# HGRN output products interleaved, chunk by chunk, with the tiles of the value projection

## What was changed

The output products are called one chunk at a time, and after each chunk comes one tile of the value group. ScalarE's copies are put in the same order. The matmuls, their sizes and their operands are the same.

```diff
-            def hgrn_out(l):
+            def hgrn_out(l, c):
                 pe.wait_ge(s["hq_in"], l + 1)
                 pe.wait_ge(s["hst"], l + 1)
-                for c in range(NC):
-                    for o in range(2):
+                for o in range(2):
...
                 project(l, G_BF, 0, 4)
-                hgrn_out(l)
-                project(l, G_BV, 0, 4)
+                for c in range(NC):
+                    hgrn_out(l, c)
+                    project(l, G_BV, c, c + 1)
                 projected(pe, l, (G_BF, G_BV))
...
                         release(act.activation(v[:, o], t[:, 0:P].rearrange("p (a n) -> p a n", a=2), ACT.Copy),
                                 (l, "ho", c, o))
-                copies(l, G_BV, 0, 4)
+                    copies(l, G_BV, c, c + 1)
                 act.wait_ge(s["conv_m"], l + 1)
```

More of the change, by code:

```diff
@@ L854, in hgrn_updates @@
                     filled(last, (l, "hu", j))
-            def hgrn_out(l):
+            def hgrn_out(l, c):
                 pe.wait_ge(s["hq_in"], l + 1)
                 pe.wait_ge(s["hst"], l + 1)
-                for c in range(NC):
-                    for o in range(2):
[L861 to L872, removed]
+                for o in range(2):
+                    t = take(pe, (l, "ho", c, o))
+                    for hp in range(2):
+                        h = 2 * hp + o
+                        last = pe.matmul(t[:, hp * HD:(hp + 1) * HD], A[:, h, c * P:(c + 1) * P],
+                                         Pn[:, c, CI + h * HD:CI + (h + 1) * HD], start=True, stop=False)
+                        for j in range(P // HB):
+                            i = c * (P // HB) + j
+                            last = pe.matmul(t[j * HB:(j + 1) * HB, hp * HD:(hp + 1) * HD],
+                                             qt[64 * o:64 * o + HD, hp, i * HB:(i + 1) * HB],
+                                             St[64 * o:64 * o + HD, hp, :, i],
+                                             start=False, stop=True, tile_position=(64 * o, j * HB))
+                    filled(last, (l, "ho", c, o))
             def router_rows(l, c):
```

## What the kernel has to compute

```
P = rmsnorm(x) @ w_in[l]                      # columns shared out among the mixers
# HGRN2, per head and chunk of tokens, state carried from chunk to chunk
inter = einsum('bhtk,bhkv->bhtv', q_c * exp(b), state)
o     = inter + einsum('bhts,bhsv->bhtv', attn, v_c)
# mLSTM values b_v are other columns of the same P
```

## Baseline

| | |
|---|---|
| time, median of 3 runs | 1451.79 us (1450.85 to 1456.97) |
| the profiled execution: its own time, the highest of the 3 | 1456.97 us |
| its span in the trace | 1456.9 us |
| TensorE busy with matmuls | 1295.5 us (89%) |
| VectorE busy | 583.0 us (40%) |
| ScalarE busy | 414.5 us (28%) |
| TensorE's share of the chain that ended last | 87% |

### Its profile

How to read it: one execution, slowest core, us unless ns; L and a number is a source line. 1 busy time by engine, 2 the same in 40 slices (tenths; PEclk the granted TensorE clock), 3 DMA queues, 4 the chain that set the end, 5 groups by cost and what they waited for, 6 DMA issues and landing times.

```text
span 1456.9 us, 19273 instructions
## 1 busy us (share of the span) xinstructions
PE 1295.5 (89%) x7426; PEld 803.5 (55%) x7426; DVE 583.0 (40%) x1383; ACT 414.5 (28%) x863; POOL 146.5 (10%) x158
## 2 busy tenths in 40 slices
PE   5999999898994999988489999998989869999883
PEld 5455758676453555544264567586764535555441
DVE  2364428777215222111253652387761332221113
ACT  4332133476041111111145121335750401111110
POOL 0000000000001233322100000000000013332220
PEclk9999899899995999999789998997989869999996
DMA  7111312001846999999742013210029469999995
GB/s 232 58 62 43 130 59 87 1 1 36 341 185 246 406 417 417 416 417 414 276 131 78 30 30 134 71 58 1 1 79 402 153 263 415 417 417 415 418 396 210
DMA packets 83258, 304.57 MB, mean 209 GB/s; under 512 B 24352, under 2 KB 34848, under 8 KB 55392
## 3 DMA queue, kind: packets, MB, share of 16 engines
q1 hardware_dynamic: 71968, 286.51, 50.1%
q0 software_dynamic: 11200, 16.83, 3.1%
HBM read 294.87 MB, written 28.33 MB: 222 GB/s over the span
## 4 chain that ended last, share of the span: by engine, by line
PE 87%; DVE 6%; issue 4%; DMA 2%; ACT 1%; SPq 0%; POOLq 0%; DVEq 0%; POOL 0%; ACTq 0%
PE bank L964 19%; PE bank L690 18%; PE bank L948 9%; PE bank L693 9%; PE bank L1063 8%; PE bank L748 4%; PE bank L766 3%; PE bank L936 3%; PE bank L980 2%; DVE area L1457 2%; PE bank L757 2%; PE bank L826 2%; PE bank L804 1%; PE bank L813 1%; PE bank L864 1%
## 5 line engine op out<-in xcount | busy, mean ns | idle before, releaser
L690 PE MATMUL bank<-area 128*128 128x256 f32 (+3 forms) x896 | 264.0, 454 | 0.0
L964 PE MATMUL bank<-area 128*64 128x256 f32 x1856 | 233.2, 408 | 21.3 <-issue 19.7
L690 PEld LDWEIGHTS bank<-area 128*128 128x128 f32 x896 | 173.3, 196 | 78.5 <-issue 56.8
L1457 DVE TENSOR_TENSOR area<-bank,C 128x512 f32<-128x512 f32 x78 | 54.0, 692 | 358.9 <-PE bank L936 334.0
L964 PEld LDWEIGHTS bank<-area 128*64 128x64 f32 x1856 | 145.8, 147 | 89.4 <-issue 30.9
L948 PE MATMUL bank<-area 128*64 128x512 f32 x544 | 131.7, 605 | 1.5 <-DVE area L2025 1.5
L693 PE MATMUL bank<-area 128*128 128x512 f32 x288 | 126.4, 595 | 0.0
L1063 PE MATMUL bank<-area 128*128 128x512 f32 x256 | 113.4, 603 | 2.3 <-DVE area L1425 2.3
L1221 ACT ACTIVATE area<-bank 64x256 f32<-64x256 f32 x68 | 25.6, 377 | 303.8 <-PE bank L964 303.8
L1111 POOL DMA_INDIRECT area<-h_rows,area x68 | 69.4, 1020 | 266.6 <-PE bank L936 221.1
L1091 POOL MEMSET area<- 128x1024 f32 x2 | 1.9, 952 | 878.9 <-PE bank L891 878.9
(11 more groups left out here) (292 smaller groups left out, 1432.5 us busy)
## 6 DMA issues: line engine op xcount, KB each, us to landing
area<-moe_w_down SPq DMA_DIRECT2D x68, 1024.0 KB
area<-moe_w_gate SPq DMA_DIRECT2D x58, 1024.0 KB
area<-moe_w_up SPq DMA_DIRECT2D x58, 1024.0 KB
area<-w_in SPq DMA_DIRECT2D x8, 2048.0 KB, 8.4
X<-moe_w_gate SPq DMA_DIRECT2D x10, 1024.0 KB
X<-moe_w_up SPq DMA_DIRECT2D x10, 1024.0 KB
area<-w_out SPq DMA_DIRECT2D x4, 2048.0 KB, 8.1
area<-y_rows SPq DMA_DIRECT2D x8, 1024.0 KB, 8.0
```

The lines of the kernel that those rows point to most:

```text
L690: last = pe.matmul(t[:, 0:n], hT[:, k, c * P:(c + 1) * P], w[:, k, a:a + n], start=(k == 0), stop=(k == KD - 1))
L964: last = pe.matmul(psum[2 + u][SLOTS * j:SLOTS * (j + 1), 0:FF], hgT[:, u, k % 4, SLOTS * (k // 4):SLOTS * (k // 4 + 1)], wgu[i][:, j, k, ...
L1457: return dve.tensor_tensor(o, a, c, ALU.mult)
```

## Expected

The prediction took TensorE to bound the stage, with only its granted clock able to change the time: 4.7 us saved a layer, 9.4 us in two, 1451.8 - 9.4 = 1442.4 us. It predicted 1442.5 us, range 1439.5 to 1452.

## Measured

The edit saved 0.75% of the run time.

| | before | after |
|---|---|---|
| median | 1455.29 us (1450.85 to 1459.52, 6 runs) | 1443.35 us (1440.57 to 1446.13, 6 runs) |
| ratio | 1 | 0.9925, 95% interval 0.9902 to 0.9948 |
| span of the profiled execution | 1456.9 us | 1443.9 us |
| mean granted clock of TensorE in it | 0.928 | 0.941 |
| first product to last value tile, layer 0 | 30.3 us | 25.5 us |

The account below looks back on a forecast made before the run.

Parts of the forecast that it names:

- TensorE alone bounds the stage: Output products and value projection: TensorE busy without a gap, same matmuls reordered, so only the granted clock can move the time.
- A short run of products won't let the clock fall: One chunk's products last 2.8 us, then 3.5 us of dense projection follows; no fall expected, 4.7 us saved a layer.
- the state updates: Small matmuls before the gate tiles, about 143 to 145.75 us, a like stretch during which the clock stays 1.00.
- The sum: Products 2.3 us and value tiles 2.4 us: 4.7 us a layer, 9.4 us in two; 1451.8 - 9.4 = 1442.4 us.
- What the later copies delay has slack: Last product ends about 8 us later, delaying the bias load and VectorE's squares; neither ends a wait of TensorE there.
- The other way: Clock falls in second chunk, short projections never restore it: 5 us more a layer, 1462 us; chance of slower 0.09.
- The 6 us: Estimated value tile at half clock: 3.55 us plus the 2.4 us lost before, put down to one slow tile.
- The step that missed: The forecast total took only the two stages' 9.4 us off 1451.8 us, with no term for time elsewhere.

## Afterwards

### Why the prediction was right, and where it was off

The main cause: before, the output products of the four chunks ran for 13.7 us without a dense matmul between them; 4.8 us into them TensorE's granted clock fell from 1.00 to 0.50 (2.4 to 1.2 GHz), and it stayed there through the rest of the products and into the first value tile. A dense matmul is one of a projection tile, with 128x128 weights and 260 columns; the products have 64 columns, most of them on a part of the array. With a value tile after each chunk the clock stays at 1.00, and the stage, from the first product to the last value tile, takes 25.5 us instead of 30.3 us in each of the two layers.

- TensorE alone bounds the stage, and the same matmuls in another order can only gain by the clock. Right. Two kernels show it is the clock and not the order. With useless dense matmuls between the products, in the old order, the clock stayed at 1.00, and about 10.7 us of added work a layer cost only 5.7 us a layer (the kernel took 1466.11 us against 1454.45 us). With one value tile moved ahead of the products and their run unbroken, the clock fell as before and the time was that of before (1453.21 us).
- A short run of products won't let the clock fall, since the state updates, small matmuls of a like length, hadn't. Right: 1.00 in all windows of both kinds. The margin was not foreseen. With products of two chunks and then two value tiles, the same mix, the clock fell once in or right behind each run of products, and the kernel took 1453.67 us, no faster than before within the noise. And with TensorE in the new order and ScalarE's copies in the old one (1451.46 us), TensorE waited 0.67 us for a bank behind the last chunk; in the one traced execution the clock fell there in both layers, and wait and fall together cost 2.4 us a layer.
- The sum: 2.3 us from the products and 2.4 us from the value tiles, 4.7 us a layer, 9.4 us in two. The stages measured 4.83 and 4.88 us, 9.7 us together, and layer 0 divides nearly as forecast, 2.4 us for either part when a value tile is counted with 3.55 us. Right in size.
- What the later copies delay has slack. Right: VectorE waited 8.1 us longer for the last copied product, but the copy that TensorE waits for behind the stage stayed at 0.40 us, and the 5.0 us won in layer 0 were still 5.0 us at the first scores of its attention.
- The other way, which had the smaller chance: the clock falls in the second chunk and the single tiles never bring it back, 1462 us. It did not happen. With pairs of chunks the clock did fall, but the two tiles behind each pair brought it back. The 6 us that this way put on a value tile at half clock were too few: they were read from a tile that had its last matmuls at full clock. At 0.43 us for each of its 16 matmul records a whole one would take about 6.9 us (an estimate from the starts in the kernel before).

The step that missed is that nothing outside the stage would move. The medians are 11.9 us apart and the two spans 13.0 us, where the stages give 9.7 us. The other 3.3 us of the spans lie elsewhere: the lead of the kernel after shrinks from 5.0 us behind layer 0's stage to 3.4 us at the start of layer 1, and grows from 8.3 us behind layer 1's stage to 11.0 us at the output projection and 13.2 us behind it. Windows of 110 us over layer 1's attention, before, after, and with the old order of the copies (busy us of PE, PEld, DVE, ACT, POOL, then granted clock, DMA share, GB/s):

```profile
980.00:1090.00 110.00, 97.16 (x611) 74.93 (x610) 80.95 (x258) 68.19 (x197) 0.00 (x0) 0.89 0.06 20
```

```profile
971.80:1081.80 110.00, 96.21 (x619) 73.80 (x618) 80.64 (x258) 68.00 (x197) 0.00 (x0) 0.95 0.09 27
```

```profile
977.40:1087.40 110.00, 97.14 (x611) 74.95 (x610) 81.00 (x258) 68.20 (x197) 0.00 (x0) 0.89 0.07 21
```

The code there is the same in all three. The clock is 0.89, 0.95 and 0.89, and from the first transposes to the output projection it is 105.0, 102.2 and 105.0 us; the kernel with pairs of chunks has 102.0 us, and the one with a single tile moved ahead, whose stages are as long as before, has 101.8 us. So this part differs between executions whatever the order of the products. The 1.8 us that the kernel after loses in layer 0's output projection are the clock as well; the first 3.5 us of it, before and then after:

```profile
371.07:374.60 3.53, 3.53 (x9) 1.62 (x10) 0.00 (x0) 0.00 (x0) 0.00 (x0) 1.00 0.84 172
```

```profile
366.06:369.60 3.54, 3.54 (x4) 1.48 (x5) 0.00 (x0) 0.00 (x0) 0.00 (x0) 0.50 0.86 194
```

With filler, with pairs of chunks and with the old copies the clock is 0.50 there too, with one tile ahead it is 1.00; whether the new order has a part in it stays open with one traced execution of each. What lies outside the stages isn't shown to belong to the change: 9.7 us are, and the interval of the ratio (7.6 to 14.3 us) holds them. The prediction also started from 1451.8 us, the median of three runs, while 26 runs of the kernel before have 1454.5 us; that the low start and the excess of the gain nearly cancelled, and 1442.5 us came out so near to 1443.35 us, is luck.

The Trainium skill, on the page "TensorE: Matmul & The Clock Gate", section "What's actually happening", says that a clock gate gives the array either half or full rate by how busy it has been of late. The two levels are those of this trace, 0.50 and 1.00. On the same page of the Trainium skill the section "HAM oscillation — how this bites in real kernels" gives the rule as avoiding gaps in which the engine is idle. Here that rule is not enough: in the 4.80 us before the clock fell TensorE was busy 4.80 us, and in the 8.86 us at clock 0.50 that followed, 8.86 us. The measurement decides: the small products back to back didn't hold the clock.

### What to carry to other kernels

Read the granted clock beside the busy share: a row that says busy 100% can be running at half speed, and the dense work right behind it pays too. Where small matmuls (few columns, part of the array) run for several microseconds, put dense matmuls that must be done anyway between them in short turns, and look at the clock again, for with turns of twice the length the kernel was no faster than before. Reorder the engine that empties the banks along with it: in the execution traced, a wait of 0.67 us behind the products and the fall of the clock that followed cost 2.4 us.

### What the runs showed of the hardware

- The clock fell 4.8 us into the run of products in both layers of the kernel before. With products of two chunks in a row it fell after 4.1 us and after about 5.5 us in layer 0, so the point at which it falls isn't fixed.
- At clock 0.50 the products slowed from 0.71 to 1.0 us a pair, mostly in the 128-row product with its weight load (0.36 to 0.62 us), while the four 64-row products hardly changed (0.35 to 0.38 us). The matmuls of a dense tile take twice as long, 0.43 us from start to start instead of 0.22 us: 5.47 us against 3.72 us for a tile only partly at half clock.
- Products of 2.7 us with a dense tile right behind them left the clock at 1.00 in every trace here. With a wait of 0.67 us between them and the tile it fell in both layers of the one execution traced; whether it always does isn't known.
